# A hybrid encoder layer on one core: zero fill moved into attention, more x buffers, attention by head pairs

## Chip, core, metric

One core of a Trainium2 chip runs the whole program. The metric is the device time of one execution in microseconds, given as the median of the runs. Engines are named as in the profile: PE (matrix products, with PEld for its weight loads), DVE (vector), ACT (activations), POOL (the general engine), SP (here only a DMA queue).

## What is computed

One encoder layer for a prompt of 256 tokens and a sample of 512, 1024 features wide. After a norm, one projection gives low-rank latents for attention, and two branches for a recurrent unit (RG-LRU). Attention and RG-LRU are normed each, joined and projected back; a mixture of 32 experts follows. The part of the reference that the change touches most:

```python
N_ATT_HEADS, QK_NOPE, QK_ROPE, V_HEAD = 8, 64, 32, 64
u = rmsnorm(x, norm1)
z = u @ w_in                      # 1024 -> 1696 columns
# mla(): q, k (64 + 32 wide per head) and v (64 wide) from the latents
scores = (einsum('bqhd,bkhd->bhqk', qn, k_nope) + einsum('bqhr,bkr->bhqk', qp, k_pe)) * scale
p = softmax(scores, axis=-1)
out = einsum('bhqk,bkhd->bqhd', p, v)     # per 128-query block, prompt and sample apart
mixed = concatenate([rmsnorm(att, att_out_norm), rmsnorm(lru, lru_out_norm)], axis=-1)
x = x + mixed @ w_out
x = x + hier_moe(rmsnorm(x, norm2), ...)  # top 2 of 8 experts in the best of 4 groups
```

## The kernel before

Tokens lie in six tiles of 128 (two of the prompt, four of the sample). Each engine's program is written out by hand; semaphores order them, and every engine and queue works in program order. Where full precision is wanted, an operand is split into a rounded high part and a low rest, and three products are added.

*Start.* SP loads x tile by tile into two buffers (`load_x`; from the third on it waits for `un`), the constants, and the tiles of w_in (`load_w`, two raw buffers). ACT takes the square sum and its root (`row_norm`), DVE scales the row (`norm_rows`, L1308, which writes it in a turned order of features), PE transposes it (L600), ACT and DVE split it into `u_high` and `u_low`. POOL splits the tiles of w_in (`split`, L493 and L495), the first four with ACT.

*Projection.* PE goes over units of one tile of w_in by one chunk of tokens (L648). Between them it does the gate products of the RG-LRU (`gates`, L611 and L614), whose convolution, gates and scans DVE and ACT work on. After L367 SP has the zero fill of the spare blocks of `expert_rows` in its queue, written from a zeroed `norm_row` of 64 partitions; the later tiles of w_in stand behind it. Then follow the up projections of q, k and v.

*Attention.* 48 steps, one head and one query tile each, head after head, in a head the six tiles in order. A step of the sample has 512 keys, one of the prompt 256. For each step PE makes the scores (L691), DVE their maximum (L1466) and its negation (L1467), ACT the exponential with its sum (L1073) into `prob`, PE turns the 128x128 blocks (L700), ACT copies them out (L1081), PE multiplies them with V (L710: the turned block is the held operand, 64 columns of V move), DVE scales the result by the reciprocal of the sum (L1473, L1475). Scores run two steps ahead in three banks, `prob` has two buffers. At the end the attention rows are turned (L722) and split, their square sums taken by ACT. Beside all this ACT and DVE split four rows of w_out (`rows_high`, `rows_low`, L1087 and L1489), POOL the four others (L530, L532) and the normed branch (L537, L539), as soon as the scores have passed the heads of q and k whose memory they take; DVE norms the branch (L1503).

*Output projection.* For each token tile and half of the columns first the branch (k = 0), then attention (k = 1), 12 products each (L803). SP loads x again for the residual sum (`load_res`). Routing follows, and then the experts in blocks of 64 tokens (L853 for gate and up, L878 for down, in column halves of the array), with weights in a ring of six slots; before the loop SP loads the first six experts in parts of 1 MB (`load_part`), part 1 of expert 3 already when the value products are done.

## Time and profile before

| | us |
|---|---|
| median of 3 runs (809.74 to 821.13) | 818.6 |
| the profiled execution | 818.04 |
| its span, first to last instruction | 816.2 |

```profile
PE 690.6 (85%) x3926; PEld 459.6 (56%) x3926; DVE 402.2 (49%) x814; ACT 260.0 (32%) x493; POOL 149.1 (18%) x116
PE   2899899999899999999945996978778777788874
DVE  4761798399956566587866321311211221211316
PEclk9999999999989699999965999999989999988998
DMA  6799310300510000332286999999999999999977
```

The first line is the busy time of each engine with its share of the span. The four below cut the span into 40 slices of 20.4 us; a digit is the busy share in tenths, PEclk the TensorE clock that was granted. Slices 1 to 8 are the start and the projection, 11 to 16 attention, 17 to 20 the output projection, 22 to 38 the experts.

### The profile page before, as it was taken

How to read it: one execution, taken by the hardware profiler on the slowest of the kernel's cores; microseconds unless marked ns; L12 is line 12 of the kernel's file. 1: busy time of each engine (PE TensorE's matmuls, PEld its weight loads, DVE VectorE, ACT ScalarE, POOL GpSimd, SP SyncE). 2: the span in 40 equal slices, each digit the busy share in tenths (PEclk: the TensorE clock that was granted, in tenths of full speed). 3: DMA queues.
4: the chain of work that ended last, by engine and by line, in shares of the span. 5: the costliest groups of instructions: out<-in, count | busy, mean ns of one | idle time of the engine just before them, and what ended most of it. 6: DMA issues, size and time to landing. Idle time of an engine off the chain costs nothing.

```text
span 816.2 us, 11266 instructions
## 1 busy us (share of the span) xinstructions
PE 690.6 (85%) x3926; PEld 459.6 (56%) x3926; DVE 402.2 (49%) x814; ACT 260.0 (32%) x493; POOL 149.1 (18%) x116
## 2 busy tenths in 40 slices
PE   2899899999899999999945996978778777788874
PEld 2788777875377678788833553434444343444431
DVE  4761798399956566587866321311211221211316
ACT  4616677636556467312110110111101011100113
POOL 5330943019103323000002010010000001000041
PEclk9999999999989699999965999999989999988998
DMA  6799310300510000332286999999999999999977
GB/s 191 213 225 208 84 52 1 110 1 26 209 50 1 1 1 2 142 116 104 104 323 256 418 419 421 421 418 419 419 419 421 421 420 418 419 419 422 414 262 295
DMA packets 60325, 197.61 MB, mean 242 GB/s; under 512 B 8192, under 2 KB 21632, under 8 KB 50048
## 3 DMA queue, kind: packets, MB, share of 16 engines
q1 hardware_dynamic: 47264, 162.53, 52.4%
q0 software_dynamic: 4896, 17.83, 5.7%
q10 hardware_dynamic: 8128, 16.78, 5.5%
q8 instruction: 21, 0.34, 0.2%
q14 instruction: 16, 0.13, 0.1%
HBM read 169.86 MB, written 27.26 MB: 242 GB/s over the span
## 4 chain that ended last, share of the span: by engine, by line
PE 40%; DMA 20%; SPq 16%; DVE 15%; issue 4%; ACT 3%; POOL 1%; POOLq 0%; ACTq 0%; DVEq 0%
DMA ring<-in_w_up 16%; SPq L443 9%; PE bank L648 9%; PE bank L803 8%; SPq L449 6%; PE bank L691 4%; PE bank L853 4%; PE bank L710 4%; PE bank L878 2%; PE bank L700 2%; DVE ring L1449 2%; PE bank L766 1%; DVE ring L1425 1%; PE bank L611 1%; DMA ring<-expert_rows,pos_i 1%
## 5 line engine op out<-in xcount | busy, mean ns | idle before, releaser
L853 PE MATMUL bank<-ring,tmp 128*64 128x256 f32 x896 | 119.5, 428 | 48.0 <-DMA ring<-in_w_up 47.1
L853 PEld LDWEIGHTS bank<-ring,tmp 128*64 128x64 f32 x896 | 71.3, 155 | 101.3 <-issue 43.6
L648 PE MATMUL bank<-u_high,w_high 128*128 128x256 f32 (+3 forms) x224 | 79.0, 353 | 6.3 <-POOL w_low L495 3.2
L1149 ACT ACTIVATE rope<-bank 64x256 f32<-64x256 f32 x40 | 15.1, 378 | 210.2 <-PE bank L853 210.2
L1587 DVE SCALAR_TENSOR_TENSOR rope<-rope,bank 64x256 f32<-64x256 f32 x40 | 16.6, 415 | 128.9 <-ACT rope L1149 128.2
L648 PE MATMUL bank<-u_low,w_high 128*128 128x256 f32 (+3 forms) x224 | 76.0, 339 | 0.0
L648 PE MATMUL bank<-u_high,w_low 128*128 128x256 f32 (+3 forms) x224 | 75.9, 339 | 0.0
L1597 DVE COPY rope<-bank 128x128 f32<-128x128 f32 x40 | 11.7, 292 | 123.8 <-PE bank L864 123.8
L853 PE MATMUL bank<-mix,tmp 128*64 128x256 f32 x384 | 47.1, 403 | 11.1 <-DMA mix<-in_w_up 11.1
L878 PE MATMUL bank<-ring,rope 128*64 128x512 f32 x224 | 54.2, 605 | 0.0
L1154 ACT ACTIVATE mix<-bank 128x512 f32<-128x512 f32 x40 | 23.9, 598 | 89.1 <-PE bank L878 89.1
L569 POOL COPY idx_now<-idx 128x1 int32 x20 | 3.6, 182 | 266.3 <-PE bank L829 266.3
L691 PE MATMUL bank<-ring 96*128 96x512 f32 (+1 forms) x96 | 50.2, 608 | 0.3 <-ACT ring L1041 0.3
L803 PE MATMUL bank<-ring_parts,mix_parts 128*128 128x512 f32 x180 | 50.2, 393 | 0.0
L648 PEld LDWEIGHTS bank<-u_high,w_high 128*128 128x128 f32 (+1 forms) x224 | 41.9, 187 | 13.2 <-DVE u_low L1318 3.5
L710 PE MATMUL bank<-ring,softm 128*128 128x64 f32 x320 | 44.7, 282 | 3.1 <-DVE mix L1475 3.1
L853 PEld LDWEIGHTS bank<-mix,tmp 128*64 128x64 f32 x384 | 28.7, 145 | 31.4 <-DMA mix<-in_w_up 12.8
L648 PEld LDWEIGHTS bank<-u_high,w_low 128*128 128x128 f32 (+1 forms) x224 | 42.0, 187 | 5.7 <-issue 0.5
L710 PEld LDWEIGHTS bank<-ring,softm 128*128 128x128 f32 x320 | 42.9, 206 | 3.9 <-issue 3.5
L648 PEld LDWEIGHTS bank<-u_low,w_high 128*128 128x128 f32 (+1 forms) x224 | 41.8, 187 | 5.3
L495 POOL TENSOR_TENSOR w_low<-ring,w_high 128x1024 fp32r<-128x1024 f32 (+1 forms) x14 | 36.3, 2593 | 17.5 <-ACT w_high L940 16.7
L1466 DVE TENSOR_REDUCE small<-bank 128x1 f32<-128x512 f32 (+1 forms) x48 | 28.8, 600 | 18.3 <-PE bank L691 16.1
(256 smaller groups left out, 1194.2 us busy)
## 6 DMA issues: line engine op xcount, KB each, us to landing
ring<-in_w_up SPq DMA_DIRECT2D x28, 1024.0 KB, 25.8
ring<-in_w_down SPq DMA_DIRECT2D x28, 1024.0 KB, 26.9
ring<-in_w_gate SPq DMA_DIRECT2D x28, 1024.0 KB, 23.7
mix<-in_w_gate SPq DMA_DIRECT2D x12, 1024.0 KB, 23.2
mix<-in_w_up SPq DMA_DIRECT2D x12, 1024.0 KB, 25.7
mix<-in_w_down SPq DMA_DIRECT2D x12, 1024.0 KB, 26.6
expert_rows<-mix ACTq DMA_DIRECT2D x80, 128.0 KB, 7.2
expert_rows<-norm_row SPq DMA_DIRECT2D x1, 7168.0 KB, 41.8
```

What stands on the lines that cost most here:

```text
L443: sp.dma_start(w[:, part * DC * F:(part + 1) * DC * F], view[bass.ds(e, 1)].rearrange("e p n -> (e p) n")).then_inc(s_wg[2 * j + q], 16)
L449: sp.dma_start(w[:, 2 * DC * F:].rearrange("p (k n) -> p k n", k=FC), wd_v[bass.ds(e, 1)].rearrange("e p k n -> (e p) k n")).then_inc(s_wd ...
L495: po.tensor_tensor(wl[:, k, :, 0:m], raw, wh[:, k, :, 0:m].bitcast(f32), ALU.subtract).then_inc(g("wlo"), 1)
L648: last = pe.matmul(psum[u % ZB][0:m, 0:tn], w[:, t % W_RING, k, 0:m], x[:, k, t0:t0 + tn], start=(k == 0 and p == 0), stop=(k == DC - 1 an ...
L691: pe.matmul(psum[n % 3][:, 0:kn], qT[0:96, h, i * P:(i + 1) * P], kT[0:96, h, k0:k0 + kn], start=True, stop=True).then_inc(g("sc"), 1)
L710: last = pe.matmul(psum[5][:, 0:VH], probT[:, n % 2, b * P:(b + 1) * P], V[:, k0 // P + b, h * VH:(h + 1) * VH], start=(b == 0), stop=(b = ...
L803: last = pe.matmul(psum[2 + 2 * half + k][:, :], x, w[:, out], start=(c == 0 and p == 0), stop=(c == LC - 1 and p == 2))
L853: last = pe.matmul(psum[q][t * WB:(t + 1) * WB, 0:F], xT[:, j, c, q * WB:(q + 1) * WB], w[:, (t * DC + c) * F:(t * DC + c + 1) * F], start ...
L878: last = pe.matmul(psum[4 + q][t * WB:(t + 1) * WB, :], hT[:, f, :], w[:, f * D + t * 512:f * D + (t + 1) * 512], start=(f == 0), stop=(f ...
L1154: ac.activation(ysb[:, q, :], psum[4 + q][:, :], ACT.Copy).then_inc(g("ye"), 1)
L1466: link(v.tensor_reduce(mx[:, k:k + 1], psum[n % 3][:, 0:kn], AX.X, ALU.max))
L1587: v.scalar_tensor_tensor(out=act_s, in0=act_t, scalar=1.0, in1=psum[q][0:WB, 0:F], op0=ALU.add, op1=ALU.mult).then_inc(g("acs"), 1)
```

## The change

- x has five buffers for six tiles, so only the sixth load waits for a norm. consts is loaded ahead of the norm row, and x1 behind the first tile of w_in. w_in is read in chunk order (feature = chunk x 128 + partition), so `norm_rows` reads and writes in the same order. The first square sum no longer waits for consts.
- The zero fill: the zeros lie in `ring`, are made on POOL after its branch work, and SP issues the fill behind the load of w_out. Of ACT, the wait for it moves from the projection to `rows_high(0)`, which is at step 13.
- Attention goes by pairs of heads: for a pair, the four sample tiles of both heads (8 steps), then the two prompt tiles of both (4 steps). `prob` (four buffers) is scaled by DVE before it is turned (`normed`). The turned blocks of 8 or 4 steps are kept, and one `values` call multiplies them with V as the held operand, 64 columns for each head of the pair, in the two column halves of the array; the result is the transposed attention, and `turn_att` goes away. Scores run three steps ahead in four banks. In DVE's order the scaling of step n+1 stands ahead of the maximum of step n+3.
- Square sums of attention: ACT squares per group, POOL adds over groups (`add_heads`), PE sums over partitions with ones (`square_sums`) behind the branch half of the first output tile.
- The splits by `rows_high`, `split_rows`, `split_branch` wait for scores by pairs (12, 24, 36, 48) and have other places in memory. x for the residual is loaded after the value products, part 1 of expert 3 after the second gather.

```diff
-        W_HIGH = [(part + j * D, ((j + 1) * D - 1) // TOK) for part, j in
-                  ((0, 0), (0, 1), (0, 3), (0, 4), (SLOT, 0), (SLOT, 1), (SLOT, 2), (0, 2))]
+        def freed(head):
+            return 2 * NT * (head // 2 + 1)
+        FREE = 2 * SLOT + DC * D
+        W_HIGH = [(FREE, 2 * NT)] + [(part + j * D, freed(((j + 1) * D - 1) // TOK)) for part, j in
+                                     ((0, 0), (0, 1), (0, 3), (SLOT, 0), (SLOT, 1), (SLOT, 2), (0, 2))]
-        prob = softm[:, 0:1024].rearrange("p (b n) -> p b n", b=2)
-        probT = softm[:, 1024:2048].rearrange("p (b n) -> p b n", b=2)
-        xin = tmp[:, 0:2 * D].rearrange("p (b n) -> p b n", b=2)
+        prob = softm[:, 0:2048].rearrange("p (b n) -> p b n", b=4)
+        probT = [t.rearrange("p (k h q) -> p k h q", h=2, q=n) for t, n in (
+            (mix[:, 0:4096], 512), (tmp[:, 0:4096], 512), (tmp[:, 4 * D:5 * D], 256))]
+        xin = [tmp[:, 0:D], tmp[:, D:2 * D], tmp[:, 5 * D:6 * D], softm[:, 0:D], softm[:, D:2 * D], tmp[:, 0:D]]
...
-        zeros = norm_row[:, 0:D]
+        zeros = ring[:, SPLIT:SPLIT + D]
...
-        ROWS_AT = {NT * (W_HIGH[j][1] + 1) + 1: j for j in range(LC)}
-        steps = [(h, i) for h in range(NH) for i in range(NT)]
+        ROWS_AT = {W_HIGH[j][1] + 1 + (j > 0): j for j in range(LC)}
+        groups = [(pair, tiles) for pair in range(NH // 2) for tiles in (range(PROMPT // P, NT), range(PROMPT // P))]
+        steps = [(2 * pair + k, i, at) for at, (pair, tiles) in enumerate(groups) for k in range(2) for i in tiles]
+        ends = [max(n for n, step in enumerate(steps) if step[2] == at) for at in range(len(groups))]
+        SCORE_BANKS = (0, 1, 2, 7)
...
+        def turned_of(at):
...
+            return probT[2 if at % 2 else (at // 2) % 2]
...
         def keys(i):
...
             def load_x(i):
-                if i >= 2:
-                    sp.wait_ge(g("un"), i - 1)
-                sp.dma_start(xin[:, i % 2, :], xv[i]).then_inc(g(f"x{i % 2}"), 16)
-            wv = A_win.rearrange("(p c) n -> p c n", c=DC)
+                if i == 5:
+                    sp.wait_ge(g("un"), 1)
+                sp.dma_start(xin[i], xv[i]).then_inc(s_xin[i], 16)
+            wv = A_win.rearrange("(c p) n -> p c n", p=P)
...
+            sp.dma_start(consts[:], A_consts).then_inc(g("consts"), 16)
...
-            sp.dma_start(consts[:], A_consts).then_inc(g("consts"), 16)
+            load_w(0)
...
-            load_w(0)
...
             load_w(5)
...
-            sp.wait_ge(g("zero"), 1)
-            sp.dma_start(ys_d[NE * WB:, :].rearrange("(p r) d -> p r d", r=EXTRA),
-                         zeros[0:WB, :].unsqueeze(1).to_broadcast([WB, EXTRA, D])).then_inc(g("ys_init"), 16)
...
+            sp.wait_ge(g("zero"), 1)
+            sp.dma_start(ys_d[NE * WB:, :].rearrange("(p r) d -> p r d", r=EXTRA),
+                         zeros[0:WB, :].unsqueeze(1).to_broadcast([WB, EXTRA, D])).then_inc(g("ys_init"), 16)
...
-            sp.wait_ge(g("pv"), len(steps))
-            load_part(3, 3, 1)
+            sp.wait_ge(g("ys_init"), 16)
+            sp.wait_ge(g("pv"), len(groups))
+            load_res(0)
+            load_res(1)
...
+            load_part(3, 3, 1)
...
+            po.wait_ge(g("ropek"), 1)
+            po.wait_ge(g("zn"), QC + KVC)
+            po.memset(zeros, 0.0).then_inc(g("zero"), 1)
...
             def split_rows(j):
-                po.wait_ge(g("sc"), NT * (W_HIGH[j][1] + 1))
+                po.wait_ge(g("sc"), W_HIGH[j][1])
...
             def split_branch(c):
-                po.wait_ge(g("sc"), NT * (LC + c + 1))
+                po.wait_ge(g("sc"), freed(LC + c))
...
-            for j in (LC, LC + 1, LC + 2, LC + 3):
-                split_rows(j)
-            for c in range(LC):
-                split_branch(c)
+            def add_heads(at):
+                pair, tiles = groups[at]
+                t = slice(tiles[0] * P, (tiles[-1] + 1) * P)
+                po.wait_ge(g("asq"), at + 1)
+                if at >= 4:
+                    po.wait_ge(g("aqs"), at - 3)
+                po.tensor_tensor(att_ssq[:, t], att_ssq[:, t], att_sq[:, at % 2, 0:len(tiles) * P], ALU.add).then_inc(g("aqs"), 1)
+            split_rows(LC)
+            split_rows(LC + 1)
+            add_heads(2)
+            add_heads(3)
+            split_rows(LC + 2)
+            split_rows(LC + 3)
+            add_heads(4)
+            split_branch(0)
+            split_branch(1)
+            add_heads(5)
+            add_heads(6)
+            split_branch(2)
+            split_branch(3)
+            add_heads(7)
...
             def scores(n):
-                h, i = steps[n]
+                h, i, _ = steps[n]
...
-                if n >= 3:
-                    pe.wait_ge(g("pr"), n - 2)
-                pe.matmul(psum[n % 3][:, 0:kn], qT[0:96, h, i * P:(i + 1) * P], kT[0:96, h, k0:k0 + kn],
+                if n >= 4:
+                    pe.wait_ge(g("pr"), n - 3)
+                pe.matmul(psum[SCORE_BANKS[n % 4]][:, 0:kn], qT[0:96, h, i * P:(i + 1) * P], kT[0:96, h, k0:k0 + kn],
...
             def turn(n):
...
-                pe.wait_ge(g("pr"), n + 1)
+                pe.wait_ge(g("nrm"), n + 1)
...
-                    last = pe.transpose(psum[3 + n % 2][:, b * P:(b + 1) * P], prob[:, n % 2, b * P:(b + 1) * P], ident)
+                    last = pe.transpose(psum[3 + n % 2][:, b * P:(b + 1) * P], prob[:, n % 4, b * P:(b + 1) * P], ident)
...
-            def values(n):
-                h, i = steps[n]
-                k0, kn = keys(i)
-                pe.wait_ge(g("pTe"), n + 1)
-                if n >= 1:
-                    pe.wait_ge(g("pve"), n)
+            def values(at):
+                pair, tiles = groups[at]
+                k0, kn = keys(tiles[0])
+                pe.wait_ge(g("pTe"), ends[at] + 1)
+                if at >= 2:
+                    pe.wait_ge(g("atT"), at - 1)
...
-                    last = pe.matmul(psum[5][:, 0:VH], probT[:, n % 2, b * P:(b + 1) * P],
-                                     V[:, k0 // P + b, h * VH:(h + 1) * VH], start=(b == 0), stop=(b == kn // P - 1))
+                    for k in range(2):
+                        h = 2 * pair + k
+                        last = pe.matmul(psum[5 + at % 2][k * VH:(k + 1) * VH, 0:kn],
+                                         V[:, k0 // P + b, h * VH:(h + 1) * VH], turned_of(at)[:, b, k, :],
+                                         start=(b == 0), stop=(b == kn // P - 1))
...
-            def turn_att(i):
...
-                for c in range(LC):
-                    last = pe.transpose(psum[6 + i % 2][:, c * P:(c + 1) * P], att[:, i, c * P:(c + 1) * P], ident)
...
+            scores(2)
+            pe.wait_ge(g("lrs"), 2)
             for n in range(len(steps)):
-                if n + 2 < len(steps):
-                    scores(n + 2)
+                if n + 3 < len(steps):
+                    scores(n + 3)
...
-                if n >= 1:
-                    values(n - 1)
-                if n - 3 >= len(steps) - NT:
-                    turn_att(n - 3 - (len(steps) - NT))
-            values(len(steps) - 1)
...
+                if n - 1 in ends:
+                    values(ends.index(n - 1))
+            values(len(groups) - 1)
...
+            def square_sums():
+                pe.wait_ge(g("asq"), len(groups))
+                pe.wait_ge(g("aqs"), len(groups) - 2)
+                for i in range(NT):
+                    last = pe.matmul(psum[0][:, i:i + 1], att_ssq[:, i * P:(i + 1) * P], ones[:, 0:1], start=(i == 0),
+                                     stop=(i == NT - 1), skip_group_check=True)
+                last.then_inc(g("asp"), 1)
...
-                            pe.wait_ge(g("atT"), i + 1)
+                            pe.wait_ge(g("atT"), len(groups))
+                            if i == 0 and half == 0:
+                                square_sums()
...
-            ac.wait_ge(g("consts"), 16)
-            ac.wait_ge(g("cols"), 16)
             def row_norm(i):
-                ac.wait_ge(g(f"x{i % 2}"), 16 * (i // 2 + 1))
-                link(ac.activation(junk, xin[:, i % 2, :], ACT.Square, accum_out=ssq[:, i:i + 1]))
+                ac.wait_ge(s_xin[i], 16)
+                link(ac.activation(junk, xin[i], ACT.Square, accum_out=ssq[:, i:i + 1]))
+                if i == 0:
+                    ac.wait_ge(g("consts"), 16)
+                    ac.wait_ge(g("cols"), 16)
...
-                if u == U_Z + 2 * (QC + KVC):
...
-                    ac.wait_ge(g("ys_init"), 16)
...
-                if n >= 2:
...
-                    ac.wait_ge(g("pT"), n - 1)
...
-                    ac.wait_ge(g("pve"), n - 3)
-                ac.activation(prob[:, n % 2, 0:kn], psum[n % 3][:, 0:kn], ACT.Exp, bias=nm[:, k:k + 1], scale=SCALE,
...
+                    ac.wait_ge(g("pT"), n - 3)
+                ac.activation(prob[:, n % 4, 0:kn], psum[SCORE_BANKS[n % 4]][:, 0:kn], ACT.Exp, bias=nm[:, k:k + 1], scale=SCALE,
...
             def pt_out(n):
-                kn = keys(steps[n][1])[1]
+                h, i, at = steps[n]
+                kn = keys(i)[1]
+                q0 = (i - groups[at][1][0]) * P
...
-                if n >= 2:
-                    ac.wait_ge(g("pv"), n - 1)
-                ac.activation(probT[:, n % 2, 0:kn], psum[3 + n % 2][:, 0:kn], ACT.Copy).then_inc(g("pTe"), 1)
+                back = 2 if at % 2 else 4
+                if at >= back:
+                    ac.wait_ge(g("pv"), at - back + 1)
+                ac.activation(turned_of(at)[:, 0:kn // P, h % 2, q0:q0 + P],
+                              psum[3 + n % 2][:, 0:kn].rearrange("p (b q) -> p b q", q=P), ACT.Copy).then_inc(g("pTe"), 1)
...
             def rows_high(j):
...
-                ac.wait_ge(g("sc"), NT * (W_HIGH[j][1] + 1))
+                if j == 0:
+                    ac.wait_ge(g("ys_init"), 16)
+                ac.wait_ge(g("sc"), W_HIGH[j][1])
...
-            def att_high(i):
-                ac.wait_ge(g("atp"), i + 1)
-                ac.activation(at_high[:, :, i * P:(i + 1) * P], psum[6 + i % 2][:, :].rearrange("p (c t) -> p c t", c=LC),
-                              ACT.Copy).then_inc(g("ath"), 1)
...
-            def att_squares(i):
...
-                ac.activation(att_junk, att[:, i, :], ACT.Square, accum_out=ssq[:, i:i + 1]).then_inc(g("asq"), 1)
+            def att_high(at):
+                pair, tiles = groups[at]
+                kn = len(tiles) * P
+                t = slice(tiles[0] * P, tiles[0] * P + kn)
+                ac.wait_ge(g("pv"), at + 1)
+                if at >= 4:
+                    ac.wait_ge(g("aqs"), at - 3)
+                square = att_ssq[:, t] if at < 2 else att_sq[:, at % 2, 0:kn]
+                ac.activation(square, psum[5 + at % 2][:, 0:kn], ACT.Square).then_inc(g("asq"), 1)
+                ac.activation(at_high[:, pair, t], psum[5 + at % 2][:, 0:kn], ACT.Copy).then_inc(g("ath"), 1)
...
+            ac.wait_ge(g("lst"), 2)
...
+            exps(1)
...
-                if n + 1 < len(steps):
-                    exps(n + 1)
+                if n + 2 < len(steps):
+                    exps(n + 2)
...
-                if n - 3 >= len(steps) - NT:
-                    att_squares(n - 3 - (len(steps) - NT))
-                if n - 4 >= len(steps) - NT:
-                    att_high(n - 4 - (len(steps) - NT))
+                if n - 2 in ends:
+                    att_high(ends.index(n - 2))
...
-            ac.wait_ge(g("asq"), NT)
-            ac.activation(rstd1, ssq, ACT.Sqrt, bias=eps, scale=1.0 / 512).then_inc(g("asd"), 1)
+            att_high(len(groups) - 1)
+            ac.wait_ge(g("asp"), 1)
+            ac.activation(rstd1, psum[0][:, 0:NT], ACT.Sqrt, bias=eps, scale=1.0 / 512).then_inc(g("asd"), 1)
...
-                v.scalar_tensor_tensor(out=un[:, i % 2, :].rearrange("t (c p) -> t p c", c=DC),
-                                       in0=xin[:, i % 2, :].rearrange("t (p c) -> t p c", c=DC), scalar=rstd1[:, i:i + 1],
-                                       in1=norm_row[:].rearrange("t (p c) -> t p c", c=DC),
+                v.scalar_tensor_tensor(out=un[:, i % 2, :], in0=xin[i], scalar=rstd1[:, i:i + 1], in1=norm_row[:],
...
-                link(v.tensor_reduce(mx[:, k:k + 1], psum[n % 3][:, 0:kn], AX.X, ALU.max))
+                link(v.tensor_reduce(mx[:, k:k + 1], psum[SCORE_BANKS[k]][:, 0:kn], AX.X, ALU.max))
...
-            def att_out(n):
-                h, i = steps[n]
+            def normed(n):
+                kn = keys(steps[n][1])[1]
...
-                v.wait_ge(g("pv"), n + 1)
-                v.tensor_scalar(att[:, i, h * VH:(h + 1) * VH], psum[5][:, 0:VH], rr[:, k:k + 1], None,
-                                ALU.mult).then_inc(g("pve"), 1)
...
-            def att_low(i):
-                v.wait_ge(g("ath"), i + 1)
-                for c in range(LC):
...
-                    ins = v.tensor_tensor(at_low[c][:, t], psum[6 + i % 2][:, c * P:(c + 1) * P],
-                                          at_high[:, c, t].bitcast(f32), ALU.subtract)
...
+                v.tensor_scalar(prob[:, k, 0:kn], prob[:, k, 0:kn], rr[:, k:k + 1], None, ALU.mult).then_inc(g("nrm"), 1)
...
+            def att_low(at):
+                pair, tiles = groups[at]
+                kn = len(tiles) * P
+                t = slice(tiles[0] * P, tiles[0] * P + kn)
+                v.wait_ge(g("ath"), at + 1)
+                v.tensor_tensor(at_low[pair][:, t], psum[5 + at % 2][:, 0:kn], at_high[:, pair, t].bitcast(f32),
+                                ALU.subtract).then_inc(g("atT"), 1)
...
+            maxes(2)
+            normed(0)
...
             for n in range(len(steps)):
-                if n + 2 < len(steps):
-                    maxes(n + 2)
-                if n >= 1:
-                    att_out(n - 1)
+                if n + 1 < len(steps):
+                    normed(n + 1)
+                if n + 3 < len(steps):
+                    maxes(n + 3)
...
-                if n - 4 >= len(steps) - NT:
-                    att_low(n - 4 - (len(steps) - NT))
+                if n - 2 in ends:
+                    att_low(ends.index(n - 2))
...
+            att_low(len(groups) - 1)
```

## Rows read from the trace of the kernel before

**Rows 1.** Windows: span, busy us per engine (x instructions), PEclk, DMA share, GB/s.
```profile
220.00:329.00 109.00, 102.18 (x602) 78.25 (x600) 70.17 (x219) 64.89 (x163) 27.27 (x16) 0.91 0.09 33
...
441.00:780.00 339.00, 276.39 (x1848) 145.68 (x1848) 74.47 (x164) 39.66 (x81) 21.73 (x38) 0.93 1.02 417
```

**Rows 2.** Zero fill and w_out: timeline, a window, waits (total, times, longest), DMA to landing.
```profile
35.96 3.85 SPq L367 DMA_DIRECT2D expert_rows<-norm_row  x1
...
80.51 1.47 POOL L493 CAST w_high<-ring 128x1024 fp32r<-128x1024 f32 x1 [26.56 <-DMA ring<-in_w_in]
...
44.00:76.00 32.00, 32.00 (x156) 26.04 (x155) 14.32 (x11) 12.26 (x19) 7.66 (x4) 1.00 0.98 202
...
PE bank L648 <- POOL w_low L495: 3.2, 2, 2.2
PE bank L648 <- DVE u_low L1318: 3.0, 2, 1.6
...
PE bank L611 <- ACT tmp L991: 1.2, 1, 1.2
...
212.32 0.37 SPq L382 DMA_DIRECT2D ring<-in_w_out  x1
...
ring<-in_w_out SPq DMA_DIRECT2D x1, 4096.0 KB, 12.7
```

**Rows 3.** Windows with low TensorE clock (third column from the right).
```profile
85.00:88.00 3.00, 3.00 (x16) 3.00 (x15) 1.90 (x1) 1.79 (x3) 2.90 (x2) 0.50 0.66 174
223.00:231.00 8.00, 6.65 (x21) 4.38 (x21) 3.93 (x13) 3.78 (x12) 0.00 (x0) 0.60 0.50 197
...
272.00:286.00 14.00, 13.32 (x40) 9.26 (x41) 4.93 (x19) 5.10 (x14) 2.86 (x2) 0.51 0.01 2
```

**Rows 4.** Chain of waits in attention: start, us, what.
```profile
223.02 0.44 DVE small L1466
...
309.63 0.49 PE bank L691 x2
...
318.52 0.91 PE bank L691 x2
319.43 0.44 PE bank L700 x4
319.87 0.84 PE bank L710 x8
...
329.22 13.65 PE bank L803 x60
```

**Rows 5.** DVE: timeline of one step, and two lines (ns least/median/most, first, last).
```profile
292.45 0.68 DVE L1466 TENSOR_REDUCE small<-bank 128x1 f32<-128x512 f32 x1
...
293.43 0.28 DVE L1475 TENSOR_SCALAR mix<-bank,small 128x64 f32<-128x64 f32 x1
...
L1283 DVE TENSOR_SCALAR rope<-consts,small x6: 268/281/445, 440.0 to 441.0; 128x128 f32<-128x128 f32 x6
...
L1489 DVE SCALAR_TENSOR_TENSOR ring_parts<-ring,cols,ring_parts x4: 1276/1276/2127, 254.3 to 318.9; 128x1024 fp32r<-128x1024 f32 x4
```

**Rows 6.** Timeline: DVE beside POOL, and POOL's split of a branch row.
```profile
99.25 3.00 POOL L495 TENSOR_TENSOR w_low<-ring,w_high 128x1024 fp32r<-128x1024 f32 x1
99.90 2.77 DVE L1358 TENSOR_SCALAR softm<-xb,cols 128x771 f32<-128x771 f32 x1
...
286.47 0.82 POOL L537 CAST ring_parts<-mix 128x768 fp32r<-128x768 f32 x1 [11.53 <-PE bank L691]
...
287.37 1.82 POOL L539 TENSOR_TENSOR mix_parts<-mix,ring_parts 128x768 fp32r<-128x768 f32 x1
```

**Rows 7.** Timeline of ACT at the start.
```profile
9.20 1.06 ACT L927 ACTIVATE tmp<-tmp 128x1024 f32<-128x1024 f32 x1 [6.99 <-DMA consts<-in_consts]
```

**Rows 8.** Timeline of PE and PEld, a down product of the experts.
```profile
512.64 0.20 PEld L878 LDWEIGHTS bank<-ring,rope 128*64 128x64 f32 x4 [0.17 <-issue]
512.64 1.94 PE L878 MATMUL bank<-ring,rope 128*64 128x512 f32 x8
```

50 lines of the change are left out of this document (15 added, 35 removed).

## The prediction

> **What bounds the kernel now.** I read four views. First the windows by stage, to see what is full where: PE in attention (102.18 of 109 us), the DMA queues in the expert stage (share 1.02) [rows 1]. Second PE's gaps in the projection and the queue of the zero fill. Two gaps stand beside that fill: its 7168 KB, issued at 35.96, fill the DMA engines at 202 GB/s and leave no room for the tiles of w_in, so POOL's split idles 26.56 us before its next tile, which comes at 80.51 [rows 2]. PE then waits 2.15 us and works at half clock from 85 to 88; a second gap of 1.22 us at 119 is for the gates, whose DVE work stood behind POOL's late splits [rows 2, 3]. Third the chain of waits in attention. At full clock it is nothing but PE: one sample step is a score product 0.91, transposes 0.44 and value products 0.84; a prompt step is 0.49 and half of 0.44 and 0.84 [rows 4]. A head (4 and 2 steps) is 11.0, eight are 88 us of the 109; the rest are two stretches at half clock [rows 3], stalls on DVE and the tail. Fourth the single operations of DVE and POOL in attention, which decide what happens when PE gets faster [rows 5, 6].
>
> The sum is made against the profiled execution, 816.2 us of span in a run of 818.0; the median of the runs is 818.6, so 0.6 is added. The runs of before lie 809.7 to 821.1, and 2% (16 us) is about what a measurement of this kernel can tell from no change.
>
> **Start.** Row 0's Square no longer waits for consts (6.99 us of idle before 9.20 [rows 7]) and takes some 1.2 us out of the chain; its Sqrt still does. L1308 now reads and writes contiguous rows and should cost the 1.28 us of L1489, also 128x1024 from two SBUF sources [rows 5], some 0.7 less than with its turned order. Against that, x1 is now issued behind a 512 KB tile of w_in, some 1.9 us at the 270 GB/s of that time (my estimate), and the first product needs rows 0 and 1 both. I get row 1's norm done 0.9 us sooner. The later rows no longer wait for a buffer (x2 to x5), but PE has only 1.0 us of gaps for the split weights and 3.0 for the low rows there, one of these the first start [rows 2]; I take 1.0. The chunk order of w_in leaves runs of 512 bytes and costs nothing; PE's products on the tile before cover it, and without them a tile is 2 us at that rate. Start: -1.9 (bounds +1 and -4.9).
>
> **Zero fill out of the projection.** Gone are the gap of 2.15, half of the 3.4 us at low clock, 1.7, and the gap of 1.22, as the four late splits no longer stand in one burst in front of the gates: -5.1 (bounds -2.2, if the gates stay late, and -5.1). From 159 to 223 DVE's chain of norms and rotations sets the time and is the same, so all of it arrives at attention. Early part: **-7.0**. Below, times are on the clock of before.
>
> **Zero fill in attention.** It is issued right behind w_out on SP (212.32), w_out lands 12.7 us after its issue, at 225.0, and 7.34 MB at the 202 GB/s of the fill alone [rows 2] need 36.3 us: it lands at 261.3. The source is the same 64 partitions, so I keep the rate. ACT waits for it in `rows_high(0)`, now at n = 13; queued behind that wait are every later exponential and every copy of a turned block. DVE stands in `rows_low(0)`, PE in turn(16). When does ACT come there? DVE's first maximum starts at 223.02 [rows 4], and three of them now stand ahead of the first scaling: 3 x 0.79, then 0.6, so turn(0) is at 226.1, some 1.7 later than before. One pair (19.6, next part), the low clock at the start 2, POOL 1, one more step 1.4: 250 to 251. So ACT waits about 10 us, and PE, with two turns and three scores still to do, idles about 9. Afterwards rows_high (1024 columns, as L927) 1.1, rows_low 1.28 and reciprocal and scaling 0.6: turn(16) at 264.3 [rows 5, 7].
>
> **The pair loop.** PE per pair: scores 8 x 0.91 + 4 x 0.49 = 9.2, transposes 4.4. The value products are 128x64 weights in alternate column halves with 512 moving columns. L878 has that form: eight records in 1.94 us, of which each adds 0.215 or half of what one of 512 columns takes alone (0.91 for the two of a score); so two run side by side [rows 4, 8]. Sixteen records: 16 x 0.215 + 0.15 = 3.58; the prompt's eight, of 256 columns, 0.95. Before, a pair took 8 x 0.84 + 4 x 0.42 = 8.4, so PE falls from 22.0 to **18.2** per pair, 15 us over four, and 24 transposes of attention rows (2.6 us) go as well.
>
> DVE per sample step: from the start of the maximum over negation and reciprocal to the start of the scaling 0.98 (292.45 to 293.43) [rows 5], then the new scaling of 128x512. No row has it. The nearest are L1358, which ended 0.42 us after POOL's split let it go (99.25 + 3.00 = 102.25, end 102.67), so 771 elements take 0.40 us or two a cycle, and L1283 (128x128, six in 1.0 us, so 0.20 each) [rows 5, 6]. That gives 0.27 + 0.13 = 0.40; at one a cycle it would be 0.66. I take 0.40, since L1358 is this operation. The old scaling (0.28, the next after 0.20) falls away. Sample step 0.98 + 0.40 = 1.38; a prompt step has 256 columns fewer: 0.27 less for the maximum and 0.13 less for the scaling, 0.98. A pair is 15.0, with attention lows (0.69 + 0.42), one L1489 (1.28) and one L1503 (768 of the same columns, 1.01) **18.3**: DVE is as full as PE. ACT, busy for 64.89 us of this stage now [rows 1], gains four squares and copies more than it loses, some 4 us: not the bound. While PE is in 3.58 us of value products DVE has work for some 2.3 us only, since the next score stands behind them: 1.3 us idle, **19.6 per pair**.
>
> The scaling reads SBUF and cannot start under a POOL instruction; L1358 waited 2.35 us so [rows 6]. In steps 21 to 28 POOL has 8 operations (three splits of w_out rows, two sums), 12.3 us, in steps 33 to 38 six, 7.4 us, both scaled by columns from the 0.82 + 1.82 of L537 and L539. One scaling per POOL operation passes: 12.3 + 8 x 0.4 - 8 x 1.38 = 4.5, likewise 2.1; a third hides in the idle time: 4.5 in all (bounds 0 and 6.6).
>
> From turn(16) to the end of the last score: rest of pair 1 13.0, pair 2 19.6, pair 3 up to there 13.0, POOL 4.5; after the stall 6.8 us at half clock (as at 224 [rows 3]), where PE needs 2.7 per step for 1.38: 3.3. Last score 264.3 + 53.4 = 317.7, before 319.4 [rows 4].
>
> **The tail.** `split_branch` 2 and 3 both wait for all 48 scores now, and stand on POOL behind the sum of group 6, which needs the 3.58 us of values, turn, copy 0.38 and Square 0.6: sum done at +6.6, branches (0.82 + 1.82 each [rows 6]) at +9.4 and +12.1, the last sum +13.0. PE is done with the values at +5.4 and waits for those. `square_sums`, twelve records behind full weight loads, some 0.11 each as a value record is now (0.84 for eight [rows 4]), 1.3: the attention half of the output projection starts at +14.4. Before it was 332.0, +12.6: L803 begins at 329.22, and twelve of its 60 records in 13.65 us are the branch half [rows 4]. Two gaps over 2 us call for one more stretch at low clock, 1.7: 317.7 + 14.4 + 1.7 = 333.8. Attention: **+1.8**.
>
> The Trainium skill speaks against interleaving: "TensorEngine Tiling (Array Packing)", Key Properties, says that a change of tiling mode drains TensorE, and here it changes 16 times. It gives no price. The row does: L878 follows L829, such a change, and its weight load stood idle for 0.17 us [rows 8]; by that all 16 are 2.7 us at most, and as the idle time lies under the records still running I add nothing.
>
> **Expert 3's up weights** are loaded after the gather instead of at 326 with idle queues: 1 MB more at 417 GB/s in the stage that DMA fills [rows 1]: **+2.5**.
>
> Sum: -7.0 + 1.8 + 2.5 = -2.7. 818.0 - 2.7 = 815.3; with the 0.6, and rounded down, 815.
>
> **Rivals.** (a) *PE stays the bound.* DVE hides fully. Then 46.5 us of PE work from 264.3 to the last value product, 3.4 of clock: last score 308.8, attention -7.1, total -11.6: **806**. For it: PE and DVE are equal to 0.1 us per pair. Against: POOL's operations block DVE for longer than a step.
> (b) *The fill doesn't stall.* It runs beside w_out (reads against writes) or lands before ACT comes. Last score 226.1 + 3 x 19.6 + 13.0 + 5.5 + 2 = 305.4: 12.3 less, **803**; with (a), 791. For it: 36.3 us from 213 is 249. Against: load_w(6), behind the fill on the same queue, landed only after it [rows 2].
> (c) *Slower: the clock.* One more stretch at half clock, and both as long as that after 272 (13.7 us [rows 3]) instead of 6.8: 27.3 us x 0.49 - 3.3 = 10.1, **826**. It gives a loss from 12 us of low clock in the loop, and over 2% only from some 45.
> (d) *Scaling at one element a cycle*: 20 x 0.26 + 12 x 0.13 = 6.8, **822**.
> (e) *The change does not do what it says*: different weights in the two halves do not overlap. Then values 7.3 and 2.0 per pair, PE 22.9 and the bound, about 3.6 us for 2.75 pairs: **825**.
>
> **How the numbers follow.** Forecast 0.42; (a) 0.15; (b) 0.15, with (a) 0.04; (c) 0.10; (d) 0.08; (e) 0.06. Leaving out (a)+(b) and the outer halves of (b) and (c) gives the range 801 to 829, which also takes in the bounds of the start. Under 802: (a)+(b), most of half of (b) and the edge of (a), 0.16. Over 835: 0.06. Rest 0.78.
>
> **What would show it.** After: no DMA wait of POOL near 55 to 80 and PE without gap there; a gap of about 9 us on PE beside a wait of ACT for the fill some 28 us into attention, and half clock behind it; the scaling 0.35 to 0.45 us alone and longer beside POOL; sixteen value records in 3.6 us; PE waiting on POOL's L539 form before the output projection. Wrong would be: no such gap (b), PE over 97% busy after it (a), or an early part that does not move although the fill has gone.

## The result and the profile after

The changed kernel takes 819.03 us in the median of 20 runs (816.63 to 821.26), beside 816.56 us (808.88 to 823.78) for the kernel before in its 20. The ratio is 1.0072, with a 95% interval of 1.0054 to 1.009: a little slower, where I had forecast 2.7 us less. The kernel before spreads over 15 us from run to run and the changed one over 5; the ratio leaves out the slowest runs of before, so it lies above that of the medians. The time was well inside the range; the sign was wrong.

The profiled execution of the changed kernel (span 817.7 us) in 40 slices, as before:

```profile
PE   2899999999885787999945988888777888768875
DVE  3582786499985775388866321122121122121217
PEclk9999999999996979999965998899999999999988
DMA  6822210300892000432286999999999999999978
```

In slices 11 to 16 PE shows 5 to 8 where it had 8 and 9s. The windows of the projection behind the old place of the fill, of attention and of the experts, answering to [rows 1]:

```profile
26.00:84.00 58.00, 55.05 (x302) 46.69 (x302) 31.71 (x38) 28.64 (x48) 25.05 (x14) 1.00 0.35 92
216.00:325.00 109.00, 81.88 (x344) 41.87 (x342) 80.67 (x208) 63.12 (x162) 27.52 (x19) 0.89 0.32 79
444.00:782.00 338.00, 276.26 (x1840) 144.37 (x1840) 72.94 (x161) 39.01 (x80) 21.61 (x37) 0.93 1.02 418
```

PE's work in attention fell by 20 us as it should, 102.18 to 81.88 of 109, and the stretch did not get shorter. Neither PE nor DVE (80.67) is full. The waits in attention (216 to 330; total, times, longest), and the two transfers from issue to landing, answering to [rows 2]:

```profile
PEld bank L733 <- DVE softm L1505: 42.0, 27, 8.6
...
PE bank L733 <- DVE softm L1505: 25.3, 15, 7.8
ACT softm L1103 <- DVE small L1498: 19.5, 16, 3.2
...
DVE small L1497 <- PE bank L724: 10.1, 5, 3.9
...
DVE xb_parts L1512 <- ACT mix_parts L1134: 7.4, 2, 4.2
ACT ring_parts L1123 <- DMA expert_rows<-ring: 7.4, 1, 7.4
...
expert_rows<-ring SPq DMA_DIRECT2D x1, 7168.0 KB, 45.1
ring<-in_w_out SPq DMA_DIRECT2D x1, 4096.0 KB, 13.8
```

L733 is `turn`, L1505 the new scaling, L1512 `att_low`, L1123 `rows_high`. PE, and its weight loads, now wait for DVE's scaling, 25.3 us in 15 holes, one of 7.8. DVE stands in `att_low` for ACT, and ACT 7.4 us for the fill.

Stages in all profiled executions, each from its own trace, in us: the first maximum; from there to the last; from there to the attention half of the output projection; that projection's rest; from there to the end of the span. The last column is the median of the timed runs; the stages come from one execution each, which can differ from its median by some us. "Attention" below is the column "to last". The kernel before ran again beside each group of experiments, with medians of 815.2 to 817.7 us, and the ratios below are to those runs. e10 to e13, e15 and e16 have six runs each, the others twelve.

| kernel | first max. | to last | tail | out-proj. | rest | median |
|---|---|---|---|---|---|---|
| before | 223.0 | 97.1 | 11.7 | 78.5 | 405.9 | 816.6 |
| changed | 217.7 | 99.4 | 14.7 | 78.7 | 407.4 | 819.0 |
| e1 changed, other source of zeros | 218.0 | 92.6 | 16.6 | 78.7 | 407.7 | 813.9 |
| e2 changed, att_low later | 217.9 | 96.8 | 14.8 | 80.6 | 406.1 | 819.9 |
| e3 both | 217.8 | 91.0 | 15.1 | 80.7 | 405.9 | 813.0 |
| e5 e3, POOL's splits last | 217.5 | 84.3 | 33.3 | 78.7 | 406.9 | 822.4 (one run) |
| e8 e3, part early | 217.8 | 91.1 | 15.1 | 80.6 | 405.9 | 811.4 |
| e11 e8, shorter DVE step | 217.8 | 83.3 | 13.8 | 80.3 | 402.9 | 801.3 |
| e12 e11, casts on ACT | 217.9 | 83.3 | 13.1 | 78.7 | 403.9 | 799.1 |
| e14 changed, shorter DVE step | 217.6 | 95.9 | 16.1 | 79.0 | 407.0 | 818.0 |
| e15 e12, x1 first | 216.2 | 84.8 | 13.0 | 78.7 | 407.0 | 798.3 |
| e4 before, fill late | 218.7 | 97.3 | 11.7 | 78.5 | 404.4 | 811.8 |
| e6 before, part late | 222.2 | 97.3 | 11.7 | 78.5 | 406.3 | 817.6 |
| e7 before, start | 220.0 | 92.3 | 11.7 | 78.6 | 404.8 | 812.5 |
| e9 before, start and fill | 217.4 | 92.3 | 11.7 | 78.6 | 404.0 | 811.4 |
| e10 before, shorter DVE step | 222.9 | 86.6 | 11.6 | 78.6 | 404.8 | 806.5 |
| e13 e9, shorter DVE step | 217.7 | 83.4 | 11.6 | 78.5 | 403.6 | 798.1 |
| e16 e13, x1 first | 215.5 | 85.1 | 11.6 | 78.5 | 405.0 | 798.2 |

From before to changed, from the unrounded values: -5.4, +2.3, +2.9, +0.1, +1.5. Of the kernels below, none leaves out any part of the computation.

### The profile page after: what moved, and what is told of

It reads as the page before. It is cut to its first block, busy times and chain, and to the rows that moved or that the text cites. A ratio compares the mean times of both kernels' runs of the same rounds, so it can differ in the third digit from the quotient of the medians.

```text
span 817.7 us, 10668 instructions
## 1 busy us (share of the span) xinstructions
PE 676.2 (83%) x3690; PEld 427.1 (52%) x3690; DVE 404.4 (49%) x798; ACT 257.6 (32%) x491; POOL 150.9 (18%) x122
## 4 chain that ended last, share of the span: by engine, by line
PE 39%; DMA 24%; SPq 18%; DVE 11%; issue 4%; ACT 3%; POOL 1%; POOLq 0%; ACTq 0%; DVEq 0%
DMA ring<-in_w_up 13%; PE bank L681 12%; SPq L458 10%; PE bank L837 8%; SPq L464 6%; DMA expert_rows<-ring 6%; DMA mix<-in_w_up 3%; PE bank L887 3%; PE bank L912 2%; PE bank L745 2%; PE bank L644 2%; PE bank L929 2%; DVE ring L1480 2%; PE bank L798 2%; PE bank L733 1%
## 5 line engine op out<-in xcount | busy, mean ns | idle before, releaser
L887 PE MATMUL bank<-ring,tmp 128*64 128x256 f32 x896 | 117.5, 422 | 40.3 <-DMA ring<-in_w_up 39.4
L887 PEld LDWEIGHTS bank<-ring,tmp 128*64 128x64 f32 x896 | 70.2, 152 | 92.6 <-issue 35.1
L1182 ACT ACTIVATE rope<-bank 64x256 f32<-64x256 f32 x40 | 15.1, 378 | 213.8 <-PE bank L887 213.8
L1616 DVE SCALAR_TENSOR_TENSOR rope<-rope,bank 64x256 f32<-64x256 f32 x40 | 16.6, 415 | 127.8 <-ACT rope L1182 127.2
L1626 DVE COPY rope<-bank 128x128 f32<-128x128 f32 x40 | 11.7, 292 | 128.2 <-PE bank L898 128.2
L887 PE MATMUL bank<-mix,tmp 128*64 128x256 f32 x384 | 50.6, 423 | 20.2 <-DMA mix<-in_w_up 20.2
L733 PE MATMUL bank<-consts,softm 128*128 128x128 f32 x160 | 30.5, 313 | 26.3 <-DVE softm L1505 25.3
L1187 ACT ACTIVATE mix<-bank 128x512 f32<-128x512 f32 x40 | 23.9, 598 | 88.9 <-PE bank L912 88.9
L733 PEld LDWEIGHTS bank<-consts,softm 128*128 128x128 f32 x160 | 21.2, 158 | 52.2 <-DVE softm L1505 42.0
L724 PE MATMUL bank<-ring 96*128 96x512 f32 (+1 forms) x96 | 45.6, 564 | 0.0
L837 PEld LDWEIGHTS bank<-ring_parts,mix_parts 128*128 128x128 f32 x180 | 33.6, 190 | 7.0
## 6 DMA issues: line engine op xcount, KB each, us to landing
expert_rows<-ring SPq DMA_DIRECT2D x1, 7168.0 KB, 45.1
```

Source lines behind the costliest of these rows:

```text
L724: pe.matmul(psum[SCORE_BANKS[n % 4]][:, 0:kn], qT[0:96, h, i * P:(i + 1) * P], kT[0:96, h, k0:k0 + kn], start=True, stop=True).then_inc(g( ...
L733: last = pe.transpose(psum[3 + n % 2][:, b * P:(b + 1) * P], prob[:, n % 4, b * P:(b + 1) * P], ident)
L837: last = pe.matmul(psum[2 + 2 * half + k][:, :], x, w[:, out], start=(c == 0 and p == 0), stop=(c == LC - 1 and p == 2))
L887: last = pe.matmul(psum[q][t * WB:(t + 1) * WB, 0:F], xT[:, j, c, q * WB:(q + 1) * WB], w[:, (t * DC + c) * F:(t * DC + c + 1) * F], start ...
L1187: ac.activation(ysb[:, q, :], psum[4 + q][:, :], ACT.Copy).then_inc(g("ye"), 1)
L1616: v.scalar_tensor_tensor(out=act_s, in0=act_t, scalar=1.0, in1=psum[q][0:WB, 0:F], op0=ALU.add, op1=ALU.mult).then_inc(g("acs"), 1)
```

## Experiments on the changed kernel

### e1, e2, e3: the fill's wait, and att_low in front of the scaling

e1 puts the zeros into `norm_row`, frees `rows_high(0)` of its wait, and loads the second norm's gains behind the fill. e2 moves `att_low`. e3 does both.

```
-        zeros = ring[:, SPLIT:SPLIT + D]
+        zeros = norm_row[:, 0:D]
...
             sp.wait_ge(g("ys_init"), 16)
+            sp.dma_start(norm_row[:], A_rows[0:1, 0:D]...).then_inc(g("rows"), 16)
             sp.wait_ge(g("pv"), len(groups))
...
-                if j == 0:
-                    ac.wait_ge(g("ys_init"), 16)
```

```
-                if n - 2 in ends:
-                    att_low(ends.index(n - 2))
+                if n - 3 in ends:
+                    att_low(ends.index(n - 3))
```

> The changed kernel with one thing different: the zeros that the fill reads lie in norm_row, not in the 1,024 columns that rows_high(0) writes. The load of the second norm's gains into norm_row goes behind the fill in SP's queue, and rows_high(0) no longer waits for the fill; the fill itself stays where it is, behind w_out. Theory F (the wait of ACT for the fill, 7.4 us, PE's hole of 7.8 us and the low clock of 13.7 us behind it ate the gain): the hole at 247 to 255 us is gone, one low stretch with it, and the kernel is 8 to 11 us faster than the changed one: 808 to 811 us, 0.5 to 1% below the kernel before. Theory D (VectorE's order sets the pace of the attention: its 1.38 us a step, its waits for ACT inside att_low, and the scaling behind them): VectorE was ahead of nobody, so the steps behind the hole go at VectorE's pace anyway and only the hole's own 7.8 us less the slack behind it comes back: 813 to 816 us. If the gain is under 2 us the fill never was what ended the attention.

> The changed kernel with one thing different: VectorE does att_low of a group one step later (behind the scaling and the maximum of that step), so that it does not stand in front of the scaling of the next product while ACT waits for values(at). The fill's wait stays. Theory D: the waits of VectorE in att_low for ACT (7.4 us in all between 216 and 330 us, the longest 4.2) shrink to under 1 us, the holes of TensorE at 270.6 and 320.8 us shrink with them, and the kernel is 2 to 5 us faster than the changed one: 814 to 817 us. Theory F: the waits only move, since the attention's length is the fill's hole and what the hole does to the clock: within 1.5 us of the changed kernel, 818 to 820 us.

> Both edits of the two kernels before it at once. If the two losses are of different places (the fill's hole at 247 us, att_low behind values in the other groups) the gains add: 805 to 809 us. If one hides behind the other, the time is that of the better one alone. Low clock: with no hole over 3 us left in the attention I expect at most 14 us of it between 216 and 330 us, against 27.3 in the changed kernel.

The fill's place in the changed kernel, first in the timeline of ACT, then of PE:

```profile
252.54 1.15 ACT L1123 ACTIVATE ring_parts<-ring,cols 128x1024 fp32r<-128x1024 f32 x1 [7.36 <-DMA expert_rows<-ring]
...
255.66 1.11 PE L733 MATMUL bank<-consts,softm 128*128 128x128 f32 x4 [7.76 <-DVE softm L1505]
```

and the windows behind it that ran near the 1.2 GHz level (PEclk is the third column from the right):

```profile
250.00:264.00 14.00, 7.74 (x28) 5.79 (x28) 8.96 (x25) 9.48 (x22) 0.32 (x1) 0.51 0.10 20
284.00:291.00 7.00, 4.60 (x17) 3.81 (x18) 6.79 (x15) 2.91 (x9) 2.06 (x1) 0.53 0.00 0
```

e1: 813.89 us, ratio 0.9981 (0.9949 to 1.0013). That is 5.1 us less than the changed kernel, in theory D's range and not in theory F's: the hole and the wait are gone, the attention is 6.8 us shorter (99.4 to 92.6), and 1.9 come back in the tail. e2: 819.94 us, 1.0053 (1.002 to 1.0085), no gain, so theory D misses here. Its trace shows a part of the reason: the attention is 2.6 us shorter, but the last stretch at low clock now reaches 4.1 us into the output projection, which takes 80.6 us instead of 78.7. (The span of that one execution is still 1.5 us shorter than the changed kernel's, while the median is 0.9 longer; the runs do not settle that rest.) e3: 813.04, 0.9992 (0.9956 to 1.0028), 6.0 us less than the changed kernel, not the 10 to 14 of a plain sum and only 0.9 beyond e1 alone, with 80.7 in the output projection and 23.9 us of low clock between 216 and 330 where I had expected 14 at most. This window of e3 holds the last stretch:

```profile
321.00:328.00 7.00, 7.00 (x25) 5.91 (x24) 0.19 (x1) 0.27 (x1) 0.19 (x1) 0.52 0.28 109
```

So the fill's wait cost 5.1 us. Yet without it the new attention is 4.5 us shorter than the old one, and its tail 4.9 longer. Something else held it.

### e5: POOL's splits out of the way

```
-            split_rows(LC)
...
+            for at in range(2, 7):
+                add_heads(at)
+            po.wait_ge(g("sc"), len(steps))
+            for k in range(LC):
+                split_rows(LC + k)
+                split_branch(k)
             add_heads(7)
```

> The kernel with both edits (other source of the zeros, att_low a step later), and POOL's eight splits of rows and branch (16 instructions, 25 us of POOL) made to wait for the last score, so that they run behind the attention's last product; POOL's six additions of squares stay. The whole kernel must get some 20 us slower, since the out-projection waits for the splits: what is read is the attention alone, from the first to the last maximum, 91.0 us with the splits in it. In it VectorE's 48 scalings took 30.0 us, 6.7 over their median. Theory D with contention (POOL's splits slow VectorE's scalings and rows_low, which both read and write SBUF, and VectorE sets the pace): no scaling in that stretch takes over 0.7 us but beside an addition, their sum falls to 22 to 25 us, and the attention takes 83 to 87 us. If VectorE isn't what the steps wait for (ACT or TensorE sets the pace), the scalings get shorter all the same and the attention stays at 89 to 92 us.

The scalings of DVE in e3, then in e5 (busy us, mean ns of one):

```profile
L1501 DVE TENSOR_SCALAR softm<-softm,small 128x512 f32<-128x512 f32 x32 | 19.7, 616 | 1.1
L1501 DVE TENSOR_SCALAR softm<-softm,small 128x256 f32<-128x256 f32 x16 | 10.3, 646 | 0.6
```

```profile
L1494 DVE TENSOR_SCALAR softm<-softm,small 128x512 f32<-128x512 f32 x32 | 15.6, 487 | 1.1
L1494 DVE TENSOR_SCALAR softm<-softm,small 128x256 f32<-128x256 f32 x16 | 6.5, 405 | 0.6
```

The sum falls from 30.0 to 22.1 us and the attention from 91.0 to 84.3: as expected, taking POOL's splits out is worth 6.7 us there. These include the clock: from the first to the last maximum e3 has 17.1 us at low clock and e5 6.8, so how much is the blocking itself and how much the low clock behind it is not separated. (One run; the whole is 822.4 us, since the splits then stand in the tail.) The longest case in the changed kernel's timeline, DVE and POOL:

```profile
283.96 2.38 DVE L1505 TENSOR_SCALAR softm<-softm,small 128x512 f32<-128x512 f32 x1
...
282.85 3.20 POOL L548 TENSOR_TENSOR ring_parts<-ring,ring_parts 128x1024 fp32r<-128x1024 f32 x1
```

The scaling that takes 0.49 us alone ends at 286.34, 0.29 us after POOL's instruction; PE's hole of 3.37 us ends with it. POOL's own instruction takes 3.20 us here and 2.41 alone: it too had waited, for DVE's `rows_low` (282.58, 1.27 us). The Trainium skill, "SBUF — State Buffer", § SBUF: two separate sides, says that the pair of ports that the two share is an exclusive lock, held for the whole instruction by whichever starts first. The trace agrees in kind with both halves of that: the scaling ends only after POOL's instruction, and POOL's after `rows_low`.

### e8, e11, e12: the last megabyte, a shorter step, casts on ACT

e8 gives `wo_high[0]` another place, so that expert 3's up weights can be loaded early as before. e11 shortens DVE's step (q comes scaled from PSUM, qT likewise); e12 has ACT do the casts of the splits, and DVE the last branch's subtraction.

```
+        first_high = [mix_parts[:, 12800:13312], xb_parts[:, 2560:3072]]
...
+            load_part(3, 3, 1)
             load_part(3, 3, 2)
```

```
-                    ins = ac.activation(qr[:, j, t0:t0 + tn], src[:, 0:tn], ACT.Copy)
+                    ins = ac.activation(qr[:, j, t0:t0 + tn], src[:, 0:tn], ACT.Copy, scale=SCALE)
...
-                link(v.tensor_reduce(mx[:, k:k + 1], psum[SCORE_BANKS[k]][:, 0:kn], AX.X, ALU.max))
-                v.tensor_scalar(nm[:, k:k + 1], mx[:, k:k + 1], -SCALE, None, ALU.mult).then_inc(g("mxd"), 1)
+                v.tensor_reduce(nm[:, k:k + 1], psum[SCORE_BANKS[k]][:, 0:kn], AX.X, ALU.max, negate=True).then_inc(g("mxd"), 1)
```

```
-                po.tensor_copy(wo_high[j], raw).then_inc(g("woh"), 1)
+                ac.activation(wo_high[j], wout[:, j, :], ACT.Copy).then_inc(g("woh"), 1)
```

> The kernel with both edits, and expert 3's up weights loaded behind the attention again, as in the kernel before: wo_high[0], which lay where they go, is put in two halves in mix_parts and xb_parts instead (rows_high(0) and rows_low(0) become two instructions each, 0.2 us more on ACT and 0.1 us on VectorE). Theory P (the late load costs the expert stage 1.3 to 2.5 us): 1 to 2.5 us below the 813.0 of the kernel with both edits, 810.5 to 812 us, which is at or under the kernel before with the fill moved alone (811.8). If the late load costs nothing: 812.5 to 813.5 us.

> The same shorter step of VectorE in the kernel with the other source of the zeros, att_low a step later and the up weights early. Theory D: VectorE sets the pace there, so 48 steps of 0.08 us and the earlier exponentials come off the end: 3 to 4 us less than 811.4, 807 to 808.5 us, and the stretch from the first to the last maximum 87 to 88.5 us against 91.1. If ACT or TensorE sets the pace at the ends of the groups, where VectorE stands idle 3.6 us anyway, half of it stays: 809 to 810.5 us.

> As the kernel before it, and the casts of POOL's splits (4 of 1.03 us, 4 of 0.82 us) moved to ACT, which is idle 35 of 98 us in this stretch, and the last branch's subtraction from POOL to VectorE, so that the tail no longer waits for four POOL instructions in a row. With POOL's splits all taken out of the attention it was 6.7 us shorter; the casts are 7.4 of the 25 us of POOL's splits, so 1.5 to 2.5 us of the contention go, and the tail (from the last maximum to the attention half of the output projection, 15.1 us) loses 1 to 2 us: 2 to 4 us less than the run before it, 804 to 806 us. If ACT's new work delays the exponentials as much: no change.

e8: 811.37 us, 0.9953 (0.9921 to 0.9985), 1.7 under e3, as expected; but its profiled execution is shorter than e3's by no more than 0.1 us in any stage. e11: 801.34, 0.9845 (0.9803 to 0.9888). I had expected 3 to 4 us from 48 steps of 0.08; it is 10.0. In the profiled executions, 12.5 us apart, the attention is 7.8 us shorter, of which the steps are 3.8. The rest goes with the clock: in e8 19.7 us from the first maximum to the attention half ran at low clock, in e11 6.8. Another 3.0 us lie in the stages behind and are not explained. e12: 799.11, 0.9815 (0.9773 to 0.9856). The stretch to the last maximum is the same 83.3; the tail is 0.8 shorter and the output projection 1.6, as no low clock falls into it. The contention that I had priced at 1.5 to 2.5 us did not show in the end.

### e14: the shorter step with the fill's wait still there

> The changed kernel as it is, fill's wait and all, with VectorE's shorter step alone. Theory D: the step counts from the fill's end on (35 steps of 0.08 us, and what it spares of low clock), 3 to 6 us below the 819.0 of the changed kernel, 813 to 816 us. What comes before the fill's end is lost in the wait: ACT only waits longer, 9 to 10 us instead of 7.4. Theory F alone (the fill's hole and the clock behind it set the end): 818 to 820 us.

818.0 us, 1.0021 (0.9992 to 1.005): 1.0 less than the changed kernel, at the edge of what the fill alone would give, though 3.5 us came off the attention (1.4 of it went to the tail). Theory D, 3 to 6 us, misses. ACT waited 7.7 us instead of 7.4. A shorter step that was worth 10 us in e11 was worth 1 behind that wait: the two losses are not independent, and the wait has to go first.

### e15: the order at the start

```
-            load_w(0)
             load_x(1)
+            load_w(0)
```

> The fastest kernel so far with the load of x1 put ahead of that of w0 again. My prediction priced w0 ahead of x1 as 0.9 us of gain to row 1 and the other x loads as 1.0. If w0 ahead of x1 holds up the first product (it needs rows 0 and 1), the first product comes 0.5 to 1 us earlier than at 18.3 us and the kernel takes 798.2 to 798.8 us; if w0 is what comes last, it comes as late as before or later, 799 to 800 us.

ACT's Square of row 1 in the changed kernel, then in e15:

```profile
12.23 1.06 ACT L959 ACTIVATE tmp<-tmp 128x1024 f32<-128x1024 f32 x1 [4.88 <-DMA tmp<-in_x]
```

```profile
10.33 1.06 ACT L957 ACTIVATE tmp<-tmp 128x1024 f32<-128x1024 f32 x1 [2.79 <-DMA tmp<-in_x]
```

The first product comes 1.7 us earlier than in e12 (16.8 against 18.5) and so does the first maximum. The attention behind it is 1.4 us longer, with 3.4 us of low clock at its beginning that e12 does not have. The median is 798.34, 0.9764 (0.972 to 0.9809), 0.8 less than e12's. The 1.7 us are seen in the trace; that they reach the end is not settled by these runs.

## Experiments on the kernel before

### e4, e6, e7, e9: the parts beside attention

e4 moves the fill (as in the change, with the zeros in `norm_row`), e6 only `load_part(3, 3, 1)`, e7 takes the start of the change, e9 is e4 and e7.

> The kernel before with one thing different: the zero fill goes behind w_out (zeros in norm_row, the load of the second norm's gains behind it), and the attention is as it was. My prediction put the fill's place in the projection at 5.1 us (bounds 2.2 and 5.1): TensorE's holes at 82 and 119 us and the half clock between 85 and 88 go, and nothing in the attention waits for the fill. So 811 to 814 us against the 816.6 of the kernel before. A rival: the attention of the kernel before, bound by TensorE, gives it back by low clock as the earlier start shifts where the clock falls: within 1.5 us of the kernel before.

> The kernel before with one thing different: the load of expert 3's up weights (1 MB) goes from behind the last product of values to behind its gate weights in the expert stage, as in the changed kernel. My prediction put it at 2.5 us: the transfer comes in a stretch in which the experts wait for weights. Expected: 818 to 820 us against the 816.4 of the kernel before, and the step from the first expert's product to the end of the span 2 to 3 us longer than 372.4 us. A rival, from the changed kernel's own trace (1.3 us in that stage): 817 to 818 us. If it is within half a microsecond of the kernel before, the expert stage is bound by something else there.

> The kernel before with the start alone changed: five x buffers, w_in loaded in chunk order, consts ahead of the norm's gains, w0 ahead of x1, VectorE's norm without its strided views. My prediction put this at 1.9 us of gain (bounds: 1 of loss, 4.9 of gain). The changed kernel's trace has the first product of the projection at 18.45 us against 18.23 before, and the same idle time behind it. Theory S (the start gives nothing: the buffers take away waits for room, but the first x and w tiles come no earlier, since the same queue brings the same bytes): within 0.7 us of the kernel before, 815.7 to 817.2 us, and the first product at 18.2 to 18.6 us. The prediction's: 813.5 to 815.5 us.

> The kernel before with the start of the changed kernel (five x buffers, w_in in chunk order) and the zero fill behind w_out, both measured alone before; attention and the place of expert 3's up weights as they were. It is the changed kernel less its attention and less the late load. If the two early parts add, 4.6 us for the fill (811.8 against 816.4) and 3.4 for the start (812.5 against 815.9) give 808 us. If the start's gain was partly that of the fill's hole (the projection of the changed kernel ends only 5.6 us before that of the kernel before, where the two single edits give 3.2 and 4.4), 810 to 811 us. Either way the attention of the kernel before is worth 8 to 11 us over that of the changed kernel as it was put together.

e4: 811.84 us, 0.9934 (0.9889 to 0.9979). The fill's place in the projection was worth 4.3 us at the first maximum and 4.6 at the end, as predicted in kind; the rival, that the clock takes it back, is out. Its window, where [rows 2] had 3.2 us of waiting for POOL:

```profile
26.00:84.00 58.00, 54.94 (x300) 46.36 (x299) 33.92 (x38) 27.89 (x46) 24.32 (x13) 1.00 0.36 97
```

e6: 817.56, 1.003 (0.9997 to 1.0063), 1.7 over the kernel before beside it. With e8's 1.7 the other way the late megabyte may cost about that, but e6's interval holds 1, its trace has only 0.4 us more behind the output projection, and e8's trace has nothing: a cost is not shown. e7: 812.48, 0.9973 (0.9938 to 1.0007; it holds 1), 3.4 under the kernel before, with 3.0 at the first maximum: more than either expectation. e9: 811.36, 0.9939 (0.9897 to 0.9982), in the range for "partly that of the fill's hole", and 5.6 us at the first maximum, where e4 and e7 would add to 7.3. The two do not add, since in e7 PE's hole of 2.15 us at 82 and the half clock behind it are gone although the fill is still there; in their place PE waits twice for the gates, 1.31 and 0.87 us. With the fill out, the start brings 1.3 us (218.7 to 217.4). At the end e9 is no better than e4, and its runs spread from 804.8 to 817.9.

### e10: a shorter step where TensorE is the bound

> The kernel before with VectorE's step made shorter and nothing else: q is scaled on ACT's way out of PSUM, so that the maximum can be negated in its own instruction, and the separate negation (48 of 0.15 us busy, some 0.08 us of start to start each) goes. There TensorE sets the pace of the attention (102.2 of 109 us busy), so VectorE's time is cover: within 1.5 us of the kernel before, 814.5 to 817.5 us, and the stretch from the first to the last maximum 95.5 to 97.5 us against 97.1. If VectorE's step counts there too: 812 to 814 us.

806.5 us, 0.9888 (0.9844 to 0.9932): 8.7 us, where my theory gave nothing. The window 256 to 286 of the kernel before, then of e10:

```profile
256.00:286.00 30.00, 26.90 (x131) 19.89 (x130) 17.41 (x51) 14.15 (x36) 10.59 (x5) 0.77 0.00 1
```

```profile
256.00:286.00 30.00, 30.00 (x199) 23.67 (x198) 18.42 (x53) 19.89 (x52) 12.87 (x7) 1.00 0.00 1
```

Before, it holds 131 matmuls of PE, and in e10 199. Two holes and the stretch at low clock of [rows 3] behind them are gone. The first hole, 1.22 us at 256.5, stands behind this pair of DVE and POOL, of which DVE's takes 1.28 us alone:

```profile
254.26 2.13 DVE L1489 SCALAR_TENSOR_TENSOR ring_parts<-ring,cols,ring_parts 128x1024 fp32r<-128x1024 f32 x1
...
254.27 1.04 POOL L530 CAST ring_parts<-ring 128x1024 fp32r<-128x1024 f32 x1 [7.41 <-PE bank L691]
```

The second hole, in the timeline of the kernel before (DVE, POOL, PE):

```profile
268.56 3.05 DVE L1503 SCALAR_TENSOR_TENSOR mix<-mix,cols,tmp 128x768 f32<-128x768 f32 x1
...
268.45 2.36 POOL L532 TENSOR_TENSOR ring_parts<-ring,ring_parts 128x1024 fp32r<-128x1024 f32 x1
...
272.68 1.94 PE L710 MATMUL bank<-ring,softm 128*128 128x64 f32 x8 [1.88 <-DVE mix L1475]
```

and the same two instructions in e10:

```profile
266.64 1.01 DVE L1503 SCALAR_TENSOR_TENSOR mix<-mix,cols,tmp 128x768 f32<-128x768 f32 x1
...
266.70 3.17 POOL L532 TENSOR_TENSOR ring_parts<-ring,ring_parts 128x1024 fp32r<-128x1024 f32 x1
```

Before, POOL started 0.11 us ahead of DVE's L1503 and held it to 3.05 us; in e10 DVE started 0.06 us ahead, took 1.01, and POOL took 3.17, for which nobody waits. In e10 DVE comes to the first pair at 253.63, 0.39 us ahead of POOL, and takes 1.28. This is no accident of one execution: all five traces with the old attention and the long step (before, e4, e6, e7, e9) have both holes, 1.22 and 1.88 us, and take 3.05 us for the instruction of L1503; all three with the short step (e10, e13, e16) have neither and take 1.01. The old attention was bound by PE except for these 3.1 us of holes, made by a few tenths of a microsecond in who comes first, and for the half clock.

How much each was worth can be read from the attention column. e13 has no low clock in this stretch and takes 83.4 us; e16 with 3.4 us of it takes 1.7 more, e10 with 6.8 takes 3.2 more. So PE, full there, loses half of the time at low clock. The kernel before, with 20.5 us of it and the 3.1 of holes, would by this come to 96.7, and measured 97.1; e7 and e9, with 10.2 us and the same holes, to 91.6, and measured 92.3. Of the 10.5 us between it and e10, then, 3.1 are the holes and about 6.8 the clock behind them (an estimate). The profiled executions are 11.7 us apart, the medians 8.7.

### e13, e16: the old attention with all the small edits

> The attention of the kernel before, with every edit beside it that has paid: the start, the fill behind w_out, and VectorE's shorter step. It lacks the changed attention altogether. If attention by pairs is worth nothing of its own once VectorE's step is shorter (theory D alone explains both kernels), it takes what the kernel with both edits and the shorter step takes, 800 to 802 us: 806.5 less 5 to 6 for the two early parts. If the clock is what VectorE's step changed (in the kernel before, TensorE's two holes at 256 and 271 us and the 13.7 us of low clock behind them are gone with the shorter step), its stretch from first to last maximum is 83 to 87 us, as long as that of the kernel with attention by pairs (83.3) or a little longer. If attention by pairs is worth what my prediction gave it (3.8 us a pair less of TensorE), 805 us or more.

> The old attention with the start's buffers, the fill behind w_out, VectorE's shorter step, and x1 ahead of w0: the edits that have paid, put together. The early 1.8 us of x1 ahead of w0 (the first product at 16.5 instead of 18.3 us) arrive at the attention in full, since nothing between is bound by a transfer: 1.8 us less than the 798.1 of the same kernel with w0 first, 796 to 797 us, and first to last maximum 83.4 us again. If the earlier start falls on another turn of the clock: 798 to 800 us.

e13: 798.12 us, 0.9786 (0.9743 to 0.9829), a little under the 800 to 802 of theory D and far from the 805 or more that the worth of attention by pairs in my prediction would need. e16: 798.16, 0.976 (0.9711 to 0.9809), where I had expected 796 to 797; the rival, another turn of the clock, holds. Its first maximum is 2.2 us earlier, but its attention 1.7 longer, with 3.4 us of low clock in its beginning; the medians agree. The attention of e13, then of e12:

```profile
218.00:302.00 84.00, 83.16 (x541) 65.11 (x542) 51.67 (x146) 57.91 (x145) 25.20 (x16) 1.00 0.46 113
```

```profile
218.00:302.00 84.00, 69.86 (x320) 35.71 (x320) 68.96 (x157) 64.26 (x163) 18.22 (x10) 0.98 0.43 101
```

The same length, 83.4 and 83.3 us, with 83.16 us of PE work in the one window and 69.86 in the other. The old form keeps PE full at full clock; in the new one each product passes score, maximum, exponential, scaling, turn and copy over three engines, and PE has holes in it. The attention by head pairs earned nothing of its own in the pairs that compare nearly like with like: e8 with e9 811.4 us each, e11 with e13 801.3 against 798.1, and e12, whose casts on ACT e13 lacks, 799.1. Both forms, so mended, beat the kernel before by about 2%.

## Why the prediction was wrong, step by step

| step | predicted | measured |
|---|---|---|
| early part | -7.0 | -5.4 |
| ACT's wait for the fill, PE's hole | 10, 9 | 7.4, 7.8 |
| turn(16), on the changed kernel's clock | 257.3 | 255.7 |
| low clock behind the hole | 6.8 | 13.7, of it 5.3 in the hole |
| **turn(16) to the end of the last score** | 53.4 | 60.5 |
| last score to the attention half, clock included | 16.1 | 15.6 |
| attention | +1.8 | +5.2 |
| behind attention | +2.5 | +1.6 |
| sum (rounded by stage) | -2.7 | +1.5 (profiled), +2.5 (medians) |

**Zero fill out of the projection** held: -5.1 predicted, 4.3 at the first maximum in e4, holes and half clock gone.

**Start** failed by its order. I had x1 behind w0 cost 1.9 us but row 1's norm still come 0.9 earlier. In the trace its Square starts at 12.23 with ACT idle 4.88 us for x1, while in the kernel before, where x1 is first, the same one starts at 10.58, and row 1's norm is done at 15.22 instead of 15.05. e15 gives 1.7 us back. The whole start was worth 1.3 us (e4 to e9) and not 1.9; the 3.0 of e7 hold the fill's hole and its half clock too.

**Zero fill in attention** was right in kind and nearly in size. I had the fill follow w_out at 202 GB/s, 49.0 us from issue to landing; it took 45.1. It ran partly beside w_out: at the 209 GB/s of its own time the 31.7 us behind w_out's landing carry only 6.6 of the 7.3 MB (an estimate). So it landed at 252.5 and not at 254.3, and turn(16) came 38.0 us behind the first maximum instead of 41.3. These 3.3 us and 0.9 behind attention went the right way by luck and hid a part of what follows. Rival (b) did not come about: ACT did wait. What it cost at the end was 5.1 us (e1), where I had priced its absence at 12.3.

**The pair loop** is the step that failed and where the sign was lost: 60.5 us instead of 53.4. Single durations were right: 16 value records in 3.65 us (3.58), the scaling 0.49 us long and 0.40 from start to start (0.40), a sample step 1.38 us in the undisturbed stretches. Adding nothing for the changes of tiling mode was right too: ahead of the value products PE stood idle 0.19 and 0.47 us in the tail, both put down to ACT's copy; the drain that the Trainium skill, "TensorEngine Tiling (Array Packing)", § Key Properties, names has no visible price here. What failed was their sum, in four places; they overlap, and the runs do not divide the 7.1 us among them. (1) The idle time of DVE during a pair's sample value products was 3.5 us, not 1.3, because the scores for its next steps stand behind them in PE's order (in e5 L1486 waits 3.47 us for PE's score each time that a next pair follows): in e5, with POOL's splits gone, 12 steps still took 21.7 to 24.7 us, not 19.6. (2) POOL's blocking, with the clock behind it, was 6.7 us (e5), not 4.5. (By its own formula the second burst of that term is 1.5 and not the 2.1 written; it changes little.) (3) DVE's wait in `att_low` for ACT, in front of the next scaling, had no term; it was worth 2.6 us of attention in e2 and 1.6 between e1 and e3. (4) Low clock between turn(16) and the last score was 18.5 us instead of 6.8. With the 5.3 in the hole and 3.4 in the tail, which I had, it is 27.3 us, the figure of rival (c); that the figures are equal is chance, since (c) had two stretches of 13.7 and there were four, of 13.7, 6.8, 3.4 and 3.4. What they cost in a loop in which PE waits anyway is not shown. Rivals (a), (d) and (e) are out: PE was busy 75% of the attention, the scaling took the forecast 0.40 us from start to start, and sixteen value records took 3.65 us and not 7.3.

**Expert 3's up weights** were put at 2.5 us. The medians of e6 and e8 move by 1.7 with them, but no trace shows more than 0.4, so the term is not borne out.

**What bounds the kernel now** was right as far as it went, and its remainder was the prize. I wrote "the rest are two stretches at half clock, stalls on DVE and the tail", 21 us, and took them as given. About 10 of them were 3.1 us of holes made where POOL and DVE blocked each other, and the clock behind; 48 tiny instructions less removed them, and that was worth 8.7 us in the medians, three times what I forecast of the whole change.

## What to carry to other kernels

Where an engine is full for some 90% of a stage, first ask what makes the other 10%, above all if it ends in low clock: taking out the hole can be worth more than making the engine's work less. Work taken from a full engine comes back only if the chain through the other engines is shorter too; count the idle time that the order of each queue leaves, not the busy sums. And give a long transfer a source that nobody else has to write.

## What the hardware did that I had not expected

- Who starts first of VectorE and GpSimd decides who is held: L1503 took 1.01 or 3.05 us, POOL's subtraction 2.36 or 3.17, by a lead of 0.1 us. At 254.26 DVE's record starts 0.01 us ahead of POOL's and it is DVE that is held, so leads that small can't be read from the trace.
- Low clock follows holes, but not each time alike. A hole of 1.92 us ahead of the first turn stands in e4 and e9 both; e4 has 6.8 us of low clock behind it and e9 none, and the first twelve steps take 22.0 us in e4 and 18.7 in e9. The kernels that keep the old attention and its holes spread over 9.5 to 17 us between runs (e4 803.8 to 813.3, before 808.4 to 825.4 in 29 runs), e10, e13 and e16 without them over 4.2 to 5.3, in six runs each. Whether the holes make that spread is not shown: e9 has both of them in an execution of 805.8 us, near its fastest.
- Low clock costs half its length where PE is full (4.1 and 4.2 us of it in the output projection of e2 and e3, 80.6 and 80.7 for 78.7; the attention of e16 and e10, above). Of the 13.7 us at 250 in the changed kernel 5.3 lie in PE's hole and cost nothing.
